# A hybrid layer on eight cores: the last phase with gates by groups of four tiles and its differences on GpSimd, and two steps of the first block moved

## What was changed

In the last phase the 24 gate tiles become 12 units: six groups of four weight tiles, for each of the two windows. A window's rows are the stationary operand now and the four tiles the moving one (512 columns), so results stand rows by columns. The gate bias, which was a value for each partition, is a row spread over all partitions, added by an instruction of its own. The output weights become 12 units of 512 columns in the order C, A, B; the C units are cut in four parts and stand, with the A units, between the last steps of the branches. Since the merged rows are not transposed any more, 16 transposes (`turn_m`) and four copies (`take_m`) follow ahead of and between the `w_o` units. The differences of branch B move from VectorE to GpSimd, and a level takes four gaps between the parts of units, where it took three. Group 0's weights are loaded ahead of the end of the phase before. In the first block `roles` is issued ahead of the block's units, and the squares of the next rows two gaps (half units) sooner. The head norms' weights and `kp` have a semaphore of their own.

```diff
+GATE_GROUPS = 6
+PLAIN = (2, 3, 5, 2, 3, 5, 2, 1, 3, 0, 4, 5)
+ROUND = (1, 0, 4, 1, 0, 4)
+GROUP_SLOT = (0, 8, 4, 12, 5, 6)
 BANKS = 3
...
+def group_load(p, sp, g):
+
+    sp.wait_ge(p.sem["unit"], p.units.free_from(g) + 1)
+    for i, tile in enumerate(p.units.group_tiles(g)):
+        sp.dma_start(region(p.buf, PLAIN[g])[:, i], p.io["w_tiles"][tile]).then_inc(p.sem["w_in"][GROUP_SLOT[PLAIN[g]]], 16)


...
@@ -1923,38 +1956,42 @@
         return self.of[name], self.base[name] + count


+PER_LEVEL = 4
+
+
 def plan_end(dm, units, ring):

     plan = Plan()
     do = plan.do
-    ring.load_free(plan, units.phase_end[1])
     do("sp", "inputs")
+    do("sp", "group", 1)
+    do("sp", "group", 2)
     do("pool", "masks")
     do("dve", "constants")
-    first, end = units.phase_end[1], units.phase_end[2]
     table = {}

     def put(g, *step):
         table.setdefault(g, []).append(step)

-    span = 2 * (dm.own_win + 3 * dm.kt) // 2 - 2
+    per, begin, span = PER_LEVEL, 1, PER_LEVEL * LEVELS + 4
     for o in range(dm.own_win):
-        at = 2 + o * span
+        at = begin + o * span
         put(at, "pe", "sums_from_start", o)
         put(at, "act", "take_sums", o)
         put(at, "dve", "decayed_queries", o)
         put(at + 1, "pe", "same_row", o)
         put(at + 1, "dve", "diagonal", o)
-        put(at, "dve", "differences", o, 0)
+        put(at, "pool", "differences", o, 0)
         put(at, "act", "growth", o, 0)
         for l in range(LEVELS):
+            base = at + 1 + per * l
+            put(base, "dve", "level_operands", o, l)
             if l + 1 < LEVELS:
-                put(at + 1 + 3 * l, "dve", "differences", o, l + 1)
-                put(at + 1 + 3 * l, "act", "growth", o, l + 1)
-            put(at + 1 + 3 * l, "dve", "level_operands", o, l)
-            put(at + 2 + 3 * l, "pe", "scores", o, l)
-            put(at + 3 + 3 * l, "dve", "pick", o, l)
-        g = at + 3 * LEVELS + 1
+                put(base, "pool", "differences", o, l + 1)
+                put(base + 1, "act", "growth", o, l + 1)
+            put(base + 1, "pe", "scores", o, l)
+            put(base + per - 1, "dve", "pick", o, l)
+        g = at + per * LEVELS + 1
         put(g, "pe", "hgrn_outputs", o)
         if o + 1 < dm.own_win:
             put(g, "pe", "hgrn_state", o)
@@ -1976,57 +2013,104 @@
         for i in range(2):
             put(at + 12 + 4 * i, "pe", "turn_c", o, i)
             put(at + 12 + 4 * i, "act", "take_c", o, i)
-    for i in range(3 * dm.kt):
-        put(max(2 * i, i + 1), "act", "gate_high", i)
-        put(max(2 * i, i + 1) + 1, "dve", "gate_low", i)
-    due, gap = {}, 0
-    for u in range(first, end):
+    put(begin + 2 * span, "sp", "rows_in")
+    for g in range(GATE_GROUPS):
+        for i in range(4):
+            at = (0, 1, 1, 2)[i] if g == 0 else (4, 5, 7, 9)[i] if g == 1 else 8 * g - 5 + 2 * i
+            put(at, "act", "gate_high", g, i)
+            put(at + (g > 0), "dve", "gate_low", g, i)
+    gap = 0
+
+    def close():
+        nonlocal gap
+        for step in table.pop(gap, ()):
+            do(*step)
+        gap += 1
+
+    after = []
+
+    def fall_due():
+        for step in after:
+            do(*step)
+        after.clear()
+
+    for n, u in enumerate(range(units.phase_end[1], units.phase_end[2])):
         kind, args, _ = units.list[u]
-        if kind == "ya" and args[0] == 0:
-            for g in sorted(x for x in table if x >= gap):
-                for step in table[g]:
-                    do(*step)
-            do("sp", "gates_in", 0)
-            do("sp", "rows_in")
-        if kind in ("bz", "gate"):
+        if kind == "bz":
             for part in range(2):
-                for step in due.pop(gap, ()):
-                    do(*step)
-                do("pe", "unit" if kind == "bz" else "gate", u, part)
-                if part == 1:
-                    n = u - first
-                    do("dve", "cut_off", n, u, *args)
-                    steps = due.setdefault(gap + 1, [])
-                    steps.append(("act", "sigmoid", n))
-                    if kind == "bz":
-                        steps.append(("dve", "silu_bz", u, *args))
-                        steps.append(("pool", "weigh_bz", *args))
-                    else:
-                        due.setdefault(gap + 2, []).append(("sp", "gate_out", *args))
...
-                gap += 1
-            if u + 1 < end and units.list[u + 1][0] == "ya":
-                for g in sorted(due):
-                    for step in due[g]:
+                do("pe", "unit", u, part)
+                if part == 0:
+                    fall_due()
+                if part == 0 and n == 0:
+                    do("sp", "bias_in", 0)
+                close()
+            after += [("dve", "cut_off", n, u, *args), ("act", "sigmoid", n), ("dve", "silu_bz", u, *args), ("pool", "weigh_bz", *args)]
+        elif kind == "gate":
+            g, o = args
+            for part in range(4):
+                do("pe", "gate", u, part)
+                if part == 0:
+                    fall_due()
+                if part == 2 and n > dm.own_win:
+                    do("sp", "gate_out", n - dm.own_win - 1)
+                    if o == 0:
+                        do("sp", "bias_in", g)
+                        if g + 2 < GATE_GROUPS:
+                            do("sp", "group", g + 2)
+                        elif g + 2 == GATE_GROUPS:
+                            do("sp", "group", 6)
+                            do("sp", "group", 7)
+                        else:
+                            do("sp", "group", 8)
+                            do("sp", "group", 9)
+                close()
+            after += [("dve", "cut_off", n, u, *args), ("act", "sigmoid", n)]
+        elif kind == "yc":
+            o, j = args
...
+                do("pe", "branch_c", u, part)
+                if part == 0:
+                    fall_due()
+                    if o == j == 0:
+                        do("sp", "gate_out", 2 * GATE_GROUPS - 1)
+                        do("sp", "group", 10)
+                        do("sp", "group", 11)
...
+        elif kind in ("ya", "yb"):
+            o, j = args
+            m = (4 if kind == "ya" else 8) + 2 * o + j
+            if kind == "yb" and o == j == 0:
+                for g in sorted(table):
+                    for step in table[g]:
                         do(*step)
-        elif kind == "ya":
-            do("pe", "branch_ab", u, *args)
-            if args[0] + 1 < dm.kt:
-                do("sp", "gates_in", args[0] + 1)
-            do("dve", "merge_ab", u, *args)
-        elif kind == "yc":
-            do("pe", "branch_c", u, *args)
-            do("dve", "merge_c", u, *args)
+                table.clear()
+            do("pe", "branch_ab", u, m)
+            fall_due()
+            if kind == "ya":
+                close()
+                close()
+            if kind == "yb" and o == 1:
+                do("pe", "turn_m", j)
...
         else:
             o, j = args
             do("pe", "rows", u, o, j)
+            if o == 0:
+                do("pe", "turn_m", 2 + j)
...
@@ -2049,25 +2133,32 @@
             sp.wait_ge(*E.from_start("yc", o))
         sp.dma_start(B["cz"][:].rearrange("p h n -> p (h n)"), D["z"][o]).then_inc(E["z_in"], 16)

-    def weights(n):
-        sp.wait_ge(S["unit"], U.last_use[U.load_before(n)] + 1)
-        sp.dma_start(U.into(B, n), io["w_tiles"][U.loads[n]]).then_inc(S["w_in"][U.slot(n)], 16)
-
...
-    def gate_out(i):
...
-    def gates_in(d):
-
-        if d == 0:
-            for i in range(4):
-                sp.wait_ge(E["gate_out"][i], 16 * (3 * dm.kt // 4))
-            sp.wait_ge(*E.from_start("hx", LEVELS * dm.own_win))
-            sp.wait_ge(*E.from_start("kq", LEVELS * dm.own_win))
-        if d >= 2:
-            sp.wait_ge(*E.from_start("merged", 3 * (d - 1)))
-        for b in range(3):
-            sp.dma_start(gate_tile(B, dm, d, b), D["gates"][b * dm.kt + d]).then_inc(E["gate_in"][d % 2], 16)
...
+    def gates_in(m):
+
+        if m == 0:
+            p.wait_taken(sp, U.no["gate", GATE_GROUPS - 1, 1])
+            for i in range(2):
+                sp.wait_ge(E["gate_out"][i], 16 * GATE_GROUPS)
+        if m >= 3:
+            p.wait_taken(sp, U.no["yc", 0, 0] + m - 3)
+        o, j = m // 2 % 2, m % 2
+        branch = (2, 0, 1)[m // 4]
+        sp.dma_start(B["gate"][:, (m + 2) % 3, :], D["gates"][2 * (2 * branch + j) + o]).then_inc(E["gate_in"][m % 3], 16)

     def rows_in():

...
@@ -2120,22 +2211,22 @@
     unit = products(p, pe)["unit"]
     lg, hk, vh = (lambda o: B["own_h"][:, 0, o, :]), (lambda o: B["own_h"][:, 1, o, :]), (lambda o: B["own_h"][:, 2, o, :])
     head = lambda ap, h: ap[:, h * P:(h + 1) * P]
-    loaded = 16 * (3 * dm.own_win + 3)
+    loaded = 16 * 3 * dm.own_win

     def gate(u, part):

-        _, (i,), (n, _) = U.list[u]
-        s, own = U.place(n) - SLOTS, BLK - dm.own
```

(211 more changed lines are left out.)

99 lines of the change are left out of this document (56 added, 43 removed).

## The program it belongs to

```python
h = rmsnorm(x, norm_w)
a_b, a_c, a_x, a_z, b_q, b_f, b_i, b_z, c_q, c_k, c_v, c_beta, c_a, c_z, g_all = split(h @ w_in)
gates = sigmoid(g_all + b_gate).reshape(bsz, seq, 3, 1024)
y_a = (a_b * causal_conv3(a_c * a_x) * silu(a_z)) @ w_out_a            # 512 -> 1024
y_b = (head_rmsnorm(hgrn2(b_q, b_f, b_i)) * silu(b_z)) @ w_out_b        # 512 -> 1024
y_c = (head_rmsnorm(delta_rule(c_q, c_k, c_v, beta, decay)) * silu(c_z)) @ w_out_c  # 1024 -> 1024
merged = gates[0] * y_a + gates[1] * y_b + gates[2] * y_c
out = rmsnorm(x + merged @ w_o, final_norm_w)
```

## The kernel as it stood

| | us |
|---|---|
| time, median of 3 | 1156.62 (1154.77 to 1158.08) |
| time of the profiled execution | 1168.47 |
| its span, slowest core (2) | 1166.7 |
| spans of the other cores | 1153.0 to 1161.8 |
| granted TensorE clock, mean of core 2 | 0.964 |

### One profiled run, no edit

One profiled execution on the slowest core, in us unless ns is written; L12 is line 12 of the kernel. 1 busy time (PEld: TensorE's weight loads), 2 busy tenths in 40 slices (PEclk: granted clock), 3 DMA queues, 4 the chain that ended last, 5 costly groups with the idle time before them and its releaser, 6 DMA issues.

```text
span 1166.7 us, 21452 instructions; the slowest of 8 cores (1153.0 to 1166.7 us)
## 1 busy us (share of the span) xinstructions
PE 1091.2 (94%) x7870; PEld 877.2 (75%) x7870; DVE 768.1 (66%) x2149; ACT 604.5 (52%) x1451; POOL 102.9 (9%) x106
## 2 busy tenths in 40 slices
PE   3969889999999999999999999989999988889997
PEld 2758677788788788777887878875788677888873
DVE  6777976877877868878777785564565167663221
ACT  4666953756864666684465663442422255563001
POOL 0112200101110110110010110000000210000000
PEclk9979989999999999999999999999999979998899
DMA  8955759645846545752753586764631444458500
GB/s 242 302 180 168 248 166 277 199 139 182 258 122 202 181 138 168 248 172 59 252 156 106 165 281 185 215 201 120 212 83 56 136 146 150 135 175 271 209 28 36
DMA packets 180216, 203.25 MB, mean 174 GB/s; under 512 B 57872, under 2 KB 140560, under 8 KB 180112
## 3 DMA queue, kind: packets, MB, share of 16 engines
q1 hardware_dynamic: 180112, 201.88, 55.6%
HBM read 155.45 MB, written 46.40 MB: 173 GB/s over the span
## 4 chain that ended last, share of the span: by engine, by line
PE 68%; DVE 17%; DMA 6%; ACT 5%; issue 4%; SPq 1%; POOL 0%; DVEq 0%; ACTq 0%; POOLq 0%
PE proj L858 12%; PE proj L855 12%; PE proj L816 6%; PE proj L2226 5%; PE proj L2137 3%; PE G L1058 3%; DVE states_cv L1524 3%; PE proj L2249 3%; PE proj L819 2%; PE N L1086 2%; DMA kept_w_exact<-w_tiles 2%; PE N L996 2%; DMA blocks_scratch<-windows_ak 1%; PE G L1046 1%; PE G L1024 1%
## 5 line engine op out<-in xcount | busy, mean ns | idle before, releaser
L855 PE MATMUL proj<-kept_h_high,kept_w_split 128*128 128x512 f32 x688 | 232.7, 403 | 1.9 <-ACT states_kp L1254 1.7
L858 PE MATMUL proj<-kept_w_split,kept_h_high 128*128 128x512 f32 x512 | 175.7, 409 | 5.2 <-DVE kept_SH L1639 3.0
L855 PEld LDWEIGHTS proj<-kept_h_high,kept_w_split 128*128 128x128 f32 x688 | 130.3, 189 | 32.9 <-issue 3.7
L855 PE MATMUL proj<-kept_h_low,kept_w_split 128*128 128x512 f32 x344 | 135.1, 393 | 0.0
L1524 DVE SCALAR_TENSOR_TENSOR states_cv<-states_craw,kept_cols,states_cv 128x256 f32<-128x256 f32 x288 | 121.1, 486 | 17.9 <-ACT states_cv L1210 17.9
L1874 POOL TENSOR_TENSOR states_cv<-states_cv,states_craw 128x512 f32<-128x512 f32 x48 | 66.5, 1385 | 623.8 <-ACT states_craw L1218 623.8
L858 PEld LDWEIGHTS proj<-kept_w_split,kept_h_high 128*128 128x128 f32 x512 | 98.2, 192 | 27.8 <-DVE kept_SH L1639 3.4
L858 PE MATMUL proj<-kept_w_split,kept_h_low 128*128 128x512 f32 x256 | 101.4, 396 | 0.0
L816 PE MATMUL proj<-kept_xr,kept_w_whole 128*128 128x260 f32 (+1 forms) x384 | 91.4, 388 | 0.0
L2137 PE MATMUL proj<-kept_h_high,kept_w_split 128*128 128x256 f32 x576 | 80.3, 299 | 0.0
L816 PEld LDWEIGHTS proj<-kept_xr,kept_w_whole 128*128 128x128 f32 x384 | 71.1, 191 | 10.0
(11 more groups left out here) (302 smaller groups left out, 1986.3 us busy)
## 6 DMA issues: line engine op xcount, KB each, us to landing
kept_w_split<-split_scratch SPq DMA_DIRECT2D x42, 1024.0 KB, 8.9
kept_w_exact<-w_tiles SPq DMA_DIRECT2D x62, 512.0 KB, 4.4
kept_w_whole<-w_tiles SPq DMA_DIRECT2D x60, 512.0 KB, 5.7
split_scratch<-kept_w_split SPq DMA_DIRECT2D x14, 1024.0 KB, 8.6
kv_scratch<-states_cv SPq DMA_DIRECT2D x48, 256.0 KB, 5.4
kept_xr<-x_turned SPq DMA_DIRECT2D x16, 512.0 KB, 7.2
blocks_scratch<-windows_ak SPq DMA_DIRECT2D x16, 512.0 KB, 5.4
windows_vin<-kv_scratch SPq DMA_DIRECT2D x16, 512.0 KB, 6.0
```

The lines of the kernel that those rows point to most:

```text
L855: x = mm(p.result(u)[:, 0:cols.stop - cols.start], w[:, s, k, :], h[:, k, cols], start=start, stop=stop)
L858: x = mm(p.result(u)[:], h[:, k, at:at + P], w[:, s:s + 4, k, :], start=start, stop=stop)
```

## Forecast, written ahead of the run

It took TensorE to bound the kernel in the last phase, multiplying or waiting for VectorE's level operands. Terms -6 -12 +3 -6 +2 sum to -19 us; it predicted 1137 us, 1123 to 1152, with chance 0.84 of faster.

## Measured

Run time went up by 2.6%.

The changed kernel takes 1185.92 us (median of 4, 1184.40 to 1190.56) against 1157.35 us before: a ratio of 1.0261, 95% interval 1.0222 to 1.0301, some 29 us slower. The ratios leave out executions in the chip's slower state, such as one of 1265.61 us of the kernel before, so they differ a little from ratios of the medians.

A forecast was written before the change was run, and what follows sets the result against it.

The forecast's parts named there:

- the gate matmuls: Last phase: 288 matmuls of 512 columns need 63 to 66 us against 69 us; with fewer edges between units, 6 us off.
- the waits for the level operands: Last phase: differences off VectorE and four gaps a level leave operands ready; 12 of TensorE's 15.4 us of waiting go.
- new transposes and the bias addition: Last phase: sixteen transposes, the wait for the last merged rows and the two-step bias add 3 us.
- the first block: TensorE's waits of 5.3 us (squares' sum) and 4.4 us (marks) shrink as both steps move ahead; 6 of 9.7 us off.
- a lower clock: A denser last phase may lower the granted clock; 2 us back.
- The way to a slower time that it named: Last five rounds find gate weight groups 5 us late each, stalling ScalarE and TensorE: about 1163 us; chance of slower 0.10.
- the units of C and A fill in between B's steps: Last phase: output products keep their columns, 63.94 us for 256; C and A units merely fill in, so no gain.
- The differences on GpSimd: Last phase: taking branch B's differences off VectorE helps operands stand ready, part of the 12 us off the waits.

## Looking back

### Why the kernel became slower, and where the prediction was wrong

**The main cause.** The changed kernel took 1185.92 us against 1157.35 us before (ratio 1.0261) above all because of one DMA of 12 KB. It copies the gate bias from a table that holds it column by column into a row in DRAM, so each of its 3072 floats is a piece of its own. With that transfer alone written as 12 rows of 1 KB, all else unchanged, the kernel took 1162.02 us, a ratio of 1.0023 to before: 24 us less by the medians, 28 by the ratios. With that transfer alone added to the kernel before, where nothing reads it, that kernel took 1179.69 us, a ratio of 1.0175, 20 us more. So both directions agree on 20 us or more. On the profiled cores the DMA engines' share from 880 to 900 us went from 0.01 to 1.10, and TensorE waited 15.7 us for the last phase's first input and 6.2 us for two loads ahead of it. "DMA: Bandwidth & Descriptors" of the Trainium skill, section "Rules for kernel authors", says that a strided last dimension lowers to one descriptor per element and that one should rearrange for a contiguous last dimension. The traces agree: 180703 packets with single floats, 177651 with the rows, 3052 fewer for 3060 fewer pieces.

How the copy delays the others is shown only in part. The same page's section "Queues, rings and completion order" says that each DMA engine consumes its descriptors in ring order. The trace agrees in that a store of 128 KB issued behind the copy took 16.0 us to land, against 1.8 to 4.8 us before. But this order does not cover all of it: two loads of 512 KB and a store, issued 4 to 6 us ahead of the copy, took 13.5, 19.6 and 19.5 us, against 3.9, 4.9 and 4.8 us before. With the copy alone added to the kernel before, such loads took 10.8 to 21.2 us on three cores. The copies of the other cores may be what they met: the eight cores issue theirs 867.4 to 877.2 us from the starts of their own spans. But no run separates a core's own copy from the others', so that stays open.

**The prediction** gave 1137 us, 20 us less than before, as the sum of five terms: the gate matmuls (-6), the waits for the level operands (-12), new transposes and the bias addition (+3), the first block (-6) and a lower clock (+2).

- *The step that failed is the inventory of the sum.* It priced the bias as an addition in two steps, part of 3 us, and had no term for fetching it, though the copy stands in the change with a flag that allows slow access. The missing term is 20 us by the run that adds the copy to the kernel before, and 24 to 28 us by the run that takes its single floats out of the changed kernel. The way to a slower time that it named, groups of gate weights that come late, did not happen in the form it gave: the waits for the splits of gate weights were 2.9 and 1.5 us in total.
- *The overlap of the gates' loads with the output weights had no term either.* The prediction had the units of C and A fill in between B's steps, and took neither gain nor loss from it. But the first merge needs a gate back from DRAM, and 8 MB of output weights were issued ahead of it. VectorE stood 20.9 us at that merge with the level operands behind it, and TensorE waited 8.6 us for them. With the contiguous copy in place, issuing the gates' loads ahead of those weights brought the time from 1162.02 to 1145.28 us, 17 us. The last phase fell from 230.1 to 217.3 us with it, by the medians of eight cores. So this was the second cause, and it ate what the rest of the change saved.
- *The waits for the level operands, of which 12 of 15.4 us were to go, grew to 18.0 us.* With the gates' loads first and the contiguous copy they were 7.8 us, to which 4.8 us of new waits for the remainders of gate weights come (3.0 and 1.8 us). So 3 of the 12 us are real.
- *The differences on GpSimd bought no time.* The prediction counted on a VectorE freed of these subtractions. In the changed kernel the mean of the 16 splits of gate weights into one of VectorE's buffers was 1543 ns, against 1222 ns with the differences back on VectorE. "GPSIMD Engine Reference" of the Trainium skill, section "Specifications", says that GpSimd and VectorE share their way to SBUF, with contention when a VectorE instruction has two inputs there, which these splits have. The trace agrees, but the differences are the smaller part of it. The two longest splits, 3.41 and 3.37 us, ran beside another product on GpSimd, that of `end_cz`, and the kernel before has such a pair too. A split beside a difference took 1.63 us (changed kernel first, then before; start us, us):

```profile
976.21 3.41 DVE L2489 TENSOR_TENSOR kept_w_split<-kept_w_whole,kept_w_split 128x1024 fp32r<-128x1024 f32 x1
975.97 2.57 POOL L2662 TENSOR_TENSOR end_cz<-end_cz,end_head_w 128x1024 f32<-128x1024 f32 x1
967.21 1.63 DVE L2489 TENSOR_TENSOR kept_w_split<-kept_w_whole,kept_w_split 128x1024 fp32r<-128x1024 f32 x1
966.97 0.79 POOL L2651 TENSOR_TENSOR end_dx<-end_g 128x256 f32<-128x256 f32 x1
```

```profile
948.75 3.33 DVE L2380 TENSOR_TENSOR kept_w_split<-kept_w_exact,kept_w_split 128x1024 fp32r<-128x1024 f32 x1
948.62 2.39 POOL L2551 TENSOR_TENSOR end_cz<-end_cz,end_head_w 128x1024 f32<-128x1024 f32 x1
```

  The two long splits alone make 271 of the 321 ns between the means. In the kernel with both repairs (the contiguous bias copy, and the gates' loads ahead of the last weights), moving the differences back to VectorE left the time the same (ratios to before 0.9891 and 0.9889), though the last phase was 3.4 us shorter by the median of eight cores. So GpSimd gave nothing and may cost a little; that is not settled.
- *The gate matmuls, 6 us less with fewer edges between units, gave 2 to 3 us.* On the chain of the kernel with both repairs twelve of them, of 512 columns each, take 2.78 us:

```profile
1036.24 2.78 PE proj L2225 x12
```

  That is 0.232 us each and 67 us for 288, where 576 of 256 columns at 0.120 us took 69 us. The 63 to 66 us of the prediction were a little low, and the few edges fewer are in neither number.
- *The first block, 6 us less, fits what was measured.* Its two steps alone gave a ratio of 0.9945 to before, 2 to 10 us less, and branch B's first step of the last phase started 4 us sooner. But the way was another than the prediction's: the two waits of 5.3 and 4.4 us went in full, and new ones of 6.1 and 4.3 us for a key and a weight's remainder came in the same stretch, so by waits alone almost nothing should have been left. What gave the time is open, so the agreement with 6 us may be luck.
- *The granted clock, 2 us for a denser phase, was not seen as an effect of this change.* The profiled execution of before had its 256 output matmuls busy 64.1 us at a clock of about 0.86. The same instructions, in the kernel that differs from before in the first block only, were busy 55.4 us at 1.00. That is 9 us between executions, in a part that the change does not touch, and it made the profiled last phase of before look longer (229.4 us from B's first step to the end, median of eight cores) than the same phase in the profiles of the kernel that differs in the first block only (216.9 us) and of the one with the copy added (216.8 us). Measured from these two, the changed kernel's last phase, 233.4 us, is some 16 us longer, and with the contiguous copy alone it still is 13 us longer (230.1 us); the order of the gates' loads makes up that difference. Against that, the rewritten phase with both repairs, 217.3 us, is no shorter. What the two repairs leave as gain over before (ratio 0.9889, 13 us) cannot be split cleanly between the first block and the last phase.

No kernel here has both repairs and the right bias values. The contiguous copy brings other numbers, so 1145 us is the time that the change has without its bias copy's cost and with the gates' loads first, not that of a finished kernel.

### What to carry to other kernels

Price every transfer of a change by the number of its pieces, not by its bytes, and look at what is in flight around it, ahead as well as behind: 12 KB in single floats cost 20 us, and they fell where the core next needed anything from DRAM. Before an engine's list gets an instruction that waits for DRAM, ask what stands behind it in the list and what was issued to the DMA queue ahead of its data; here the order of five lines was worth 17 us. When a profile is read for a sum, check its granted clock against other executions of the same code before taking a phase's length as the base.

### What the runs showed of the hardware

With a DMA of 3072 pieces of 4 bytes on each core, the DMA engines of the profiled core had a share of 1.10 and 0.71 over two windows of 20 us, at 87 and 24 GB/s. Transfers issued 4 to 6 us ahead of that core's copy took 13.5 to 19.6 us to land where they took 3.9 to 4.9 us without it. Place and size of the wait differ from core to core: for the last phase's first input it was 27.1 us on one core of the changed kernel and 9.1 us on another of the same run, while in other runs 21.3 us fell within the phase before on one core, and 20.9 us at the start of the last phase on another.

A VectorE subtraction of 128x1024 with two inputs in SBUF took 1.22 us alone, and 3.33 to 3.41 us when it began 0.1 to 0.3 us after a GpSimd product of the same size, which itself took 2.39 to 2.57 us.

The same 256 matmuls ran at a granted clock of 0.86 in one execution and 1.00 in another, with TensorE fully busy in both: 64.1 and 55.4 us. The first is not a mix of 1.2 and 2.4 GHz alone (0.50 and 1.00). From 1055 to 1093 us, which reaches into that stretch, it was 0.81 in each window of 2 us, with TensorE busy for 37.7 of the 38 us:

```profile
1055.00:1093.00 38.00, 37.68 (x183) 33.24 (x183) 10.52 (x24) 6.05 (x21) 0.00 (x0) 0.81 0.75 241
```
